# Three low halves move from GpSimd to VectorE, and the second gate's broadcast moves behind the router

**Trace summary.** How to read it: one execution, slowest core, us unless ns; L and a number is a source line. 1 busy time by engine, 2 the same in 40 slices (tenths; PEclk the granted TensorE clock), 3 DMA queues, 4 the chain that set the end, 5 groups by cost and what they waited for, 6 DMA issues and landing times.

```text
span 545.7 us, 8638 instructions
## 1 busy us (share of the span) xinstructions
PE 442.5 (81%) x3433; PEld 308.3 (57%) x3433; DVE 248.7 (46%) x606; ACT 164.4 (30%) x314; POOL 125.8 (23%) x112
## 2 busy tenths in 40 slices
PE   2659999999999885998599899999684756669683
PEld 0339999878889563897498665444331231313131
DVE  2250581357728729668723745545512232323023
ACT  4044444552845356516117111111100010100013
POOL 3018997642460008237700000000000000000000
PEclk9969999999999998699698699999986888969898
DMA  7989956526657987515649559999999999996982
GB/s 289 411 220 354 314 158 202 182 78 250 214 188 276 335 323 241 182 58 224 258 184 397 229 223 337 413 406 412 389 424 424 421 422 421 425 422 265 428 331 82
DMA packets 53791, 161.14 MB, mean 295 GB/s; under 512 B 5769, under 2 KB 31474, under 8 KB 41714
## 3 DMA queue, kind: packets, MB, share of 16 engines
q1 hardware_dynamic: 53040, 159.44, 77.1%
q10 hardware_dynamic: 642, 1.08, 0.5%
q0 software_dynamic: 64, 0.02, 0.0%
HBM read 159.47 MB, written 1.05 MB: 294 GB/s over the span
## 4 chain that ended last, share of the span: by engine, by line
PE 57%; DMA 21%; DVE 12%; SPq 4%; ACT 3%; issue 2%; ACTq 0%; DVEq 0%
PE bank L1743 21%; PE bank L2115 13%; DMA ring<-in_w_expert_up_dram 6%; DMA ring<-in_w_ada_dram 4%; DMA extra<-in_w_expert_up_dram 4%; DMA fifth<-in_w_expert_up_dram 4%; DMA ring<-in_w_expert_down_dram 3%; PE bank L2004 3%; PE bank L2132 3%; PE bank L2081 2%; PE bank L1714 2%; DVE diag L1425 2%; PE bank L1843 1%; DVE probs L1296 1%; SPq L629 1%
## 5 line engine op out<-in xcount | busy, mean ns | idle before, releaser
L524 POOL TENSOR_TENSOR ring_lo<-ring,whi 128x512 fp32r<-128x512 f32 x88 | 116.7, 1362 | 142.4 <-ACT whi L793 142.3
L2115 PE MATMUL bank<-ring,xgT 128*32 128x512 f32 (+2 forms) x352 | 79.0, 643 | 23.7 <-DMA ring<-in_w_expert_up_dram 11.0
L2115 PEld LDWEIGHTS bank<-ring,xgT 128*32 128x32 f32 (+1 forms) x352 | 25.2, 128 | 76.1 <-issue 73.8
L2132 PE MATMUL bank<-ring,aT 128*32 128x512 f32 (+1 forms) x88 | 36.0, 682 | 21.4 <-DMA more<-in_w_expert_down_dram 19.9
L2115 PE MATMUL bank<-extra,xgT 128*32 128x512 f32 (+2 forms) x112 | 49.0, 597 | 0.0
L793 ACT ACTIVATE whi<-ring 128x2048 fp32r<-128x2048 f32 (+1 forms) x25 | 46.2, 1860 | 5.7 <-DMA ring<-in_w_in_dram 5.6
L1743 PE MATMUL bank<-whi,hThi 128*128 128x256 f32 (+1 forms) x144 | 41.9, 291 | 5.5 <-DVE ring_lo L1171 5.5
L1620 DVE SCALAR_TENSOR_TENSOR thg<-thg,bank 128x256 f32<-128x256 f32 x10 | 4.2, 421 | 86.3 <-ACT thg L1015 86.3
L1743 PE MATMUL bank<-ring_lo,hThi 128*128 128x256 f32 (+1 forms) x144 | 41.6, 289 | 0.0
L1743 PE MATMUL bank<-whi,hTlo 128*128 128x256 f32 (+1 forms) x144 | 41.6, 289 | 0.0
L2115 PE MATMUL bank<-fifth,xgT 128*32 128x512 f32 (+1 forms) x80 | 39.6, 654 | 0.0
(11 more groups left out here) (364 smaller groups left out, 1043.7 us busy)
## 6 DMA issues: line engine op xcount, KB each, us to landing
ring<-in_w_ada_dram SPq DMA_DIRECT2D x24, 1024.0 KB, 9.7
ring<-in_w_expert_gate_dram SPq DMA_DIRECT2D x21, 1024.0 KB, 11.3
ring<-in_w_expert_up_dram SPq DMA_DIRECT2D x21, 1024.0 KB, 13.3
ring<-in_w_in_dram SPq DMA_DIRECT2D x16, 1024.0 KB, 9.2
more<-in_w_expert_down_dram SPq DMA_DIRECT2D x14, 1024.0 KB, 15.5
ring<-in_w_expert_down_dram SPq DMA_DIRECT2D x9, 1024.0 KB, 15.4
extra<-in_w_expert_down_dram SPq DMA_DIRECT2D x7, 1024.0 KB, 12.6
extra<-in_w_expert_gate_dram SPq DMA_DIRECT2D x6, 1024.0 KB, 10.2
```

The source lines that it names most:

```text
L524: ins = eng.tensor_tensor(lo[:, w], chunk(kind, n)[:, w], hi[:, w].bitcast(F32), ALU.subtract)
L2115: ins = pe.matmul(bank[2 + pb][rows_of, part.start * FF:part.stop * FF], xgT[d % 2][:, k, pb * P + j * width:pb * P + (j + 1) * width], pa ...
L2132: ins = pe.matmul(bank[4 + half][rows_of, :], aT[u % 2][:, t, rows_of], down_slot(first + j)[:, t, half * 512:half * 512 + 512], start=(t ...
```

**Old kernel.**

- device time: 545.25 us, median of 3 runs (542.47 to 545.46)
- profiled execution: 547.54 us, its span 545.7 us
- TensorE matmuls busy: 442.5 us (81%)
- VectorE busy: 248.7 us (46%)
- ScalarE busy: 164.4 us (30%)
- GpSimd busy: 125.8 us (23%)
- the chain that ended last, by engine: TensorE 57%, DMA 21%, VectorE 12%
- low half of a whole chunk by VectorE at 228.74 us: 2.29 us
- low half, a quarter of a chunk, by GpSimd: 1.362 us, mean of 88
- granted TensorE clock, 268.4 to 278 us: 0.69
- granted TensorE clock, 278 to 285 us: 1.00
- granted TensorE clock, 304 to 310 us: 0.60
- DMA share and rate, 382 to 532 us: 0.97, 398 GB/s

**Task.**

```python
def token_mixer(h, ...):
    ...
    merged = g_a * (o_a @ w_up_a) + g_b * (o_b @ w_up_b)   # (256, 1024)
    return merged @ w_out                                  # w_out: (1024, 1024)

def reference(x, c, ...):
    mod = cond @ w_ada[l] + b_ada[l]
    sh1, sc1, gt1, sh2, sc2, gt2 = jnp.split(mod[:, None, :], 6, axis=-1)
    h = rms_norm(x, g_norm1[l]) * (1.0 + sc1) + sh1
    x = x + gt1 * token_mixer(h, ...)
    h = rms_norm(x, g_norm2[l]) * (1.0 + sc2) + sh2
    x = x + gt2 * hier_moe(h, ...)     # router, then 2 of 32 experts per token
    return rms_norm(x, g_final)
```

**Modification.** The low halves of `upb` 1, `out` 0 and `out` 1 are computed by VectorE, no longer by GpSimd, as whole chunks or parts of one; the low half of `upa` 1, already VectorE's, moves between merging steps too. ScalarE makes the high half of `out` 0 one step earlier. `diag2` is built after VectorE has added the second output product. The broadcasts `gb2` and `gb3`, and ScalarE's copies of them, come after the router's products. TensorE's filling matmuls there become eight narrow ones in place of three wide ones. SyncE's issues of expert weights that waited on `gb3` wait on `out1`, and the down weights of expert 2 are issued last.

```diff
@@ -125,8 +125,8 @@
     o += [("PVb1", act), ("adt4", dve)] + score("dsa", 1) + [("ada5", dve)] + turn("dsa", 0) + [("adt5", dve), ("PVa0", dve)]
     o += turn("dsa", 1) + [("PVa1", dve), ("gb0", act), ("gb1", act)]
     o += [("up0", dve), ("up1", dve), ("rsh", dve)] + [(f"up{n}", dve) for n in range(2, KD)]
-    o += [("out0", dve), ("gb2", act), ("out1", dve), ("gb3", act), ("x1T0", act), ("out2", dve), ("x1T1", act)]
-    o += [("out3", dve), ("x1T2", act), ("x1T3", act), ("rt0", dve), ("rt1", dve), ("pos", dve), ("counts", dve)]
+    o += [("out0", dve), ("out1", dve), ("x1T0", act), ("out2", dve), ("x1T1", act), ("out3", dve), ("x1T2", act), ("x1T3", act)]
+    o += [("rt0", dve), ("rt1", dve), ("gb2", act), ("gb3", act), ("pos", dve), ("counts", dve)]
     return o
 
 
@@ -173,7 +173,7 @@
 
 def by_pool(kind, n):
 
-    return kind != "upa" and (kind, n) != ("win", 0)
+    return kind != "upa" and (kind, n) not in (("win", 0), ("upb", 1), ("out", 0), ("out", 1))
 
 
 def layer_kernel(nc, x, c, positions, w_ada, b_ada, g_norm1, w_in, g_kv_latent, w_kv_up, pe_cmp_k,
@@ -513,16 +513,17 @@
         def user(kind, n):
             return CHUNKS[CHUNK_AT[kind, n]][0]
 
-        def low_part(eng, kind, n):
+        def low_part(eng, kind, n, first=0, last=4):
 
             eng.wait_ge(whi_ready, SPLITS.index((kind, n)) + 1)
             hi, lo = split_part(kind, n)
-            wd = WINC[n][1] - WINC[n][0] if kind == "win" else CH
-            step = KD * wd // 4 if by_pool(kind, n) else KD * wd
-            for at in range(0, KD * wd, step):
-                w = slice(at, at + step)
+            quarter = KD * (WINC[n][1] - WINC[n][0] if kind == "win" else CH) // 4
+            per = 1 if by_pool(kind, n) else last - first
+            for at in range(first, last, per):
+                w = slice(at * quarter, (at + per) * quarter)
                 ins = eng.tensor_tensor(lo[:, w], chunk(kind, n)[:, w], hi[:, w].bitcast(F32), ALU.subtract)
-            ins.then_inc(wlo_pool if by_pool(kind, n) else wlo_dve, 1)
+            if last == 4:
+                ins.then_inc(wlo_pool if by_pool(kind, n) else wlo_dve, 1)
 
         def chunk_source(kind, n):
             if kind == "ada":
@@ -640,8 +641,7 @@
                 sp.wait_ge(mT_lo, KD)
                 gate_and_up(1, expert(1))
                 downs(1, expert(1))
-                made(sp, "gb3")
-                downs(2, expert(2))
+                made(sp, "out1")
                 gate_and_up(2, expert(2))
                 gate_and_up(3, expert(3))
                 made(sp, "out3")
@@ -649,6 +649,8 @@
                 gate_and_up(5, expert(5))
                 made(sp, "rt1")
                 downs(3, expert(3))
+                made(sp, "gb3")
+                downs(2, expert(2))
 
                 def last_downs():
 
@@ -961,15 +963,12 @@
                 for t in range(KD):
                     act.wait_ge(mT_sum, t + 1)
                     act.activation(mThi[:, t, :], mT[:, t, :], ACT.Copy).then_inc(mT_hi, 1)
-                    if t == 4:
-                        high_part("out", 0)
-                        high_part("out", 1)
+                    if t in (3, 4):
+                        high_part("out", t - 3)
                 made(act, "up7")
                 high_part("out", 2)
                 high_part("out", 3)
-                copy_out("gb2", gt2bc[:, 0:512], bank_of("gb2")[:, :])
                 x1_squares(0)
-                copy_out("gb3", gt2bc[:, 512:], bank_of("gb3")[:, :])
                 x1_squares(1)
                 x1_turned(0)
                 x1_squares(2)
@@ -986,6 +985,8 @@
                 act.wait_ge(rms_ready, 3)
                 for m in range(M):
                     act.activation(by_blocks(x1hi, m), by_rows(x1, m), ACT.Copy, scale=tiny[:, 4 + m:5 + m]).then_inc(hi_ready, 1)
+                for n in range(2):
+                    copy_out(f"gb{n + 2}", gt2bc[:, n * 512:n * 512 + 512], bank_of(f"gb{n + 2}")[:, :])
                 act.wait_ge(rt_shift, 1)
                 act.activation(r4[:, 1, :, :], r4[:, 0, :, :], ACT.Exp).then_inc(rt_exp, 1)
                 act.wait_ge(rt_shift, 2)
@@ -1396,7 +1397,6 @@
                 settle()
                 dve.tensor_reduce(wshs[:, :], wsh[:, :, :].rearrange("p k n -> p n k"), AX, ALU.add).then_inc(shift_ready, 1)
                 pv_a_low(1)
-                low_part(dve, "upa", 1)
 
                 def merged_low(t):
                     dve.wait_ge(mT_hi, t + 1)
@@ -1418,12 +1418,14 @@
                     dve.tensor_tensor(mT[:, t, :], mT[:, t, :], tmp_up[:, t % 2, :], ALU.add).then_inc(mT_sum, 1)
                     if t > 0:
                         merged_low(t - 1)
+                    if t < 2:
+                        low_part(dve, ("upa", "upb")[t], 1)
+                    if t in (4, 5):
+                        low_part(dve, "out", 0, 2 * (t - 4), 2 * (t - 4) + 2)
+                    if t == 6:
+                        low_part(dve, "out", 1, 0, 1)
                 merged_low(KD - 1)
-                drained(dve, "adt5")
-                dve.wait_ge(mT_lo, KD)
-                for k in range(KD):
-                    ins = dve.tensor_scalar(diag2[:, k * P:(k + 1) * P], ident[:, :], modT[:, 40 + k:41 + k], None, ALU.mult)
-                ins.then_inc(diag_ready, 1)
+                low_part(dve, "out", 1, 1, 4)
 
                 drained(dve, "gb1")
                 dve.wait_ge(x_again, 16)
@@ -1435,6 +1437,12 @@
                                          gt1bc[:, n * CH:(n + 1) * CH].unsqueeze(1).to_broadcast([P, M, CH]), ALU.mult))
                     settle()
                     drain_done(dve.tensor_tensor(xv, xv, xr[:, :, n * CH:(n + 1) * CH], ALU.add))
+                    if n == 1:
+                        drained(dve, "adt5")
+                        dve.wait_ge(mT_lo, KD)
+                        for k in range(KD):
+                            ins = dve.tensor_scalar(diag2[:, k * P:(k + 1) * P], ident[:, :], modT[:, 40 + k:41 + k], None, ALU.mult)
+                        ins.then_inc(diag_ready, 1)
 
                 dve.wait_ge(squares, 3)
                 do(dve.tensor_reduce(tiny[:, 4:4 + M], tiny[:, 8:16].rearrange("p (m n) -> p m n", m=M), AX, ALU.add))
@@ -2012,10 +2020,6 @@
                         ins = cross(b[:, m * CH:(m + 1) * CH], lambda k: [v[:, k, m * P:(m + 1) * P] for v in (mThi, mTlo)],
                                     lambda k: [v[:, k, :] for v in w], (lambda k: pe.wait_ge(mT_lo, k + 1)) if n + m == 0 else None)
                     done(ins)
-                    if n < 2:
-                        pe.wait_ge(diag_ready, 2)
-                        b = begin(f"gb{n + 2}")
-                        done(pe.matmul(b[:, :], ones[:, :], diag2[:, n * 512:n * 512 + 512], start=True, stop=True))
                     if n > 0:
                         drained(pe, f"out{n - 1}")
                         turn_x(f"x1T{n - 1}", n - 1, x1)
@@ -2037,13 +2041,17 @@
                 drained(pe, "x1T3")
                 for m in range(M):
                     done(router(m, range(6, KD)))
+                pe.wait_ge(diag_ready, 2)
+                for n in range(2):
+                    b = begin(f"gb{n + 2}")
+                    done(pe.matmul(b[:, :], ones[:, :], diag2[:, n * 512:n * 512 + 512], start=True, stop=True))
+
                 def stay_warm(times):
 
                     for _ in range(times):
-                        pe.matmul(bank[7][:, :], ident[:, :], gt2bc[:, 0:512], start=True, stop=True)
-
-                drained(pe, "gb2")
-                stay_warm(3)
+                        pe.matmul(bank[4][:, 0:P], ident[:, :], ones[:, :], start=True, stop=True)
+
+                stay_warm(8)
 
                 pe.wait_ge(sel_ready, 1)
                 b = begin("pos")
@@ -2062,6 +2070,7 @@
 
                 def first_gathers():
 
+                    drained(pe, "gb3")
                     pe.wait_ge(pick_ready, 1)
                     for n, (src, ready, m) in enumerate((s, w, m) for s, w in ((x1hi, hi_ready), (x1lo, lo_ready)) for m in range(M)):
                         pe.wait_ge(ready, m + 1)
```

**Forecast.** TensorE and its feeding bound about 165 to 382 us, then streamed expert weights. Savings of 12.5 us plus about 1 us, less about 0.5 us, leave 13 us: 532.2 us, range 528.5 to 536.5.

**After the run.** New time over old: 0.9754, so faster.

The changed kernel takes 531.61 us, median of 4 runs (530.62 to 533.70), against 545.36 us for the kernel before in the same comparison (542.47 to 550.42). The ratio is 0.9754 with a 95% interval of 0.9715 to 0.9793, so it is 13.75 us faster.

What follows compares the result with a forecast made beforehand.

Steps and rivals of the forecast that it cites:

- The main cause: Around the output product, TensorE's longest wait is for the second gate's diagonal, built inside GpSimd's low-half run: 6.3 us.
- Where the diagonal went: Diagonal and broadcasts were to move behind the router, where TensorE runs dummy matmuls and waits anyway.
- What the low halves bring: Three halves go to VectorE, taking GpSimd out of the merging stage; TensorE's wait for merged low halves was 1.5 us.
- slips: Other delays of the first output product, put at about 1 us of saving.
- The fit into the gaps: Merging steps need about 1.6 us of VectorE per 2.9 us, so halves of 2.29 us should fit.
- The way to a loss that the prediction named: Longer merging steps, GpSimd late for products three and four, half-clock gathers: 548 us; slower by over 1% had chance 0.03.
- The sum: Waits, broadcasts and slow second output product make 12.5 us, plus about 1 us for slips.
- The term that was wrong: A shorter warm-up before the routing products may keep the clock low for the gathers, costing about 0.5 us.
- Reaching the end: Time won around the output product should reach the end nearly whole, as the weight stream waits on buffers TensorE frees.

**Why the prediction was right.**

The forecast was 532.2 us (528.5 to 536.5), and 531.61 us was measured. The ratio's interval stands for 11.3 to 15.5 us saved, so a miss of only 0.6 us is partly luck. Its points in turn:

**The main cause, as forecast in kind.** Before, VectorE built the second gate's diagonal in 9.74 us while GpSimd worked on low halves, and TensorE, which works in order, stood 6.3 us before the broadcast that needed it. With diagonal and broadcasts alone moved behind that work, the kernel took 534.55 us against 545.4: 10.85 of the 13.75 us. The cause of the slow diagonal is GpSimd running beside it. With the low halves alone moved, the diagonal took 9.89 us and the kernel 544.8 us; when GpSimd was also held back until the diagonal was built, the diagonal took 1.66 us and the kernel 532.53 us, with both broadcasts still between the products.

**Where the diagonal went.** The prediction has diagonal and broadcasts move behind the router. Only the broadcasts do. The diagonal is built after VectorE's second addition to `x`, when GpSimd has only its last quarter to do, and takes 2.69 us, for which nothing waits. The place matters: with the broadcasts late but the diagonal built early, beside GpSimd, it took 10.04 us, VectorE's first addition came late, TensorE's transposes waited 3.7 us for it, and the kernel took 538.12 us.

**What the low halves bring.** The prediction wrote as if taking GpSimd out of the merging stage and moving the broadcasts were one step. They are two. The low halves alone gave 544.8 us, where no gain can be measured, and 2.15 us in the trace from the first merging product to the first weights freed by the expert products. They remove the last merging steps' delay, 1.5 us of waiting in the first output product and its slips. They don't speed up the diagonal, because GpSimd's two remaining halves slide under it, and TensorE waits 7.9 us for it in place of 6.3. With the diagonal and the broadcasts already moved they take the kernel from 534.55 to 531.61 us, though the intervals of the two ratios overlap, and bring 2.26 us in the same stretch of the trace.

**The fit into the gaps held.** VectorE's parts took 2.29, 1.22 and 1.75 us. The eight merging products with what lies between them ended 25.0 us after their start (227.93 to 252.96 us), as before. No output product waited for GpSimd's two halves, which ended at 267.64 us, 3.5 us before the fourth product began. The way to a loss that the prediction named, with longer merging steps and GpSimd late, did not happen.

**The sum.** The waits (6.3 + 1.5 us), the broadcasts (2.07 + 0.86) and the slow second product (7.53 - 5.75 = 1.78) make 12.5 us, and 1 us was allowed for slips, 13.5 in all. From the first merging product to the last addition to `x` the traces show 62.93 us before and 48.96 us after, 13.97 less, which leaves 1.46 us for the slips. The long wait, part of the broadcasts and the slow second product are one loss. While TensorE stood before the broadcast its granted clock fell to 0.52 (264 to 268.4 us), and over the broadcast and the second product it was 0.69. Where GpSimd was held back and TensorE did not wait, the broadcast took 0.86 us in place of 2.07 and the second product 5.75 us in place of 7.53. So the wait cost 6.3 + 1.21 + 1.78 = 9.3 us, the largest part of what was won. The two broadcasts themselves cost 1.72 us, and by just that the kernel with GpSimd held back is longer than the changed one up to the last addition (50.68 and 48.96 us).

**The term that was wrong.** The prediction took off 0.5 us because a shorter run of filling matmuls might leave the clock low for the gathers. From the last addition to `x` to the end of the first expert products, the three kernels traced with the narrow filling took 30.80 us (the changed one), 30.15 and 30.18 us, and the three with the wide one 30.59 us (the one before), 30.30 and 30.14 us. So the filling makes no difference that these traces show, and the term measured 0.21 us, less than their scatter. The clock had been low in the gathers of the kernel before too, with the wide filling. This is one of its windows: us, then busy time with count for TensorE, weight load, VectorE, ScalarE and GpSimd, granted clock, DMA share, GB/s.

```profile
307.00:309.00 2.00, 2.00 (x11) 2.00 (x11) 1.89 (x7) 0.00 (x0) 0.00 (x0) 0.50 0.42 176
```

In the changed kernel's profiled execution the clock was full in the gathers and fell behind them, so that the first expert products took 8.04 us in place of 7.06. These are its windows, with the same columns.

```profile
291.00:293.00 2.00, 0.98 (x8) 1.01 (x9) 1.97 (x4) 0.00 (x0) 0.00 (x0) 1.00 1.06 446
293.00:295.00 2.00, 1.65 (x12) 1.17 (x11) 1.84 (x8) 0.52 (x2) 0.00 (x0) 1.00 0.96 406
...
297.00:299.00 2.00, 2.00 (x14) 1.85 (x14) 1.17 (x7) 0.89 (x2) 0.00 (x0) 0.80 0.04 8
299.00:301.00 2.00, 2.00 (x12) 1.21 (x12) 1.31 (x3) 0.00 (x0) 0.00 (x0) 0.50 0.00 0
301.00:303.00 2.00, 2.00 (x20) 1.24 (x18) 0.97 (x2) 0.00 (x0) 0.00 (x0) 0.85 0.00 0
```

At 0.50 the engine runs at 1.2 GHz, at 1.00 at 2.4 GHz. It had waited 1.1 us before the gathers and 0.7 us within them, and the clock stood at 0.50 afterwards. In the kernel with only diagonal and broadcasts moved, the same waits stood in the trace, and there the gathers were the slow ones (3.33 us, and 3.37 in the kernel before) and the first expert products took 7.06 us. The total moved by 0.65 us between the two. What decides between them isn't shown.

**Reaching the end.** The forecast that time won here reaches the end nearly whole held: from the first merging product to the first weights freed by the expert products the trace is 13.76 us shorter, and the medians differ by 13.75 us. That they agree so closely is chance, given the interval of 11.3 to 15.5 us.

**What to carry to other kernels.**

When an in-order engine waits for a row of tiny operations that seem far too slow, look at what the neighbouring engine does in that very stretch, not in the stage as a whole: moving the neighbour's earlier work away brought no gain that could be measured, and one wait that kept its later work out of 1.7 us then brought 12.3 us between the medians, 10.6 us of it in the trace of the stage. Either keep GpSimd out of the stretch in which VectorE makes what TensorE needs next, or move that work, and the product that needs it, behind GpSimd's; here each cured the same loss (532.53 and 534.55 us against 544.8 and 545.4). Moving the product but not the work left 538.12 us. Judge such parts by a stage of the trace when a streamed tail scatters by 2 us or more.

**What the runs showed of the hardware.**

Small VectorE operations beside GpSimd's ran at GpSimd's pace, one for one. With the low halves alone moved, the eight of the diagonal took 9.89 us beside eight of GpSimd's that took 9.96 us; alone such an operation takes 0.27 to 0.29 us, beside them 1.30 us. Its inputs are `ident` and a column of `modT`, both in SBUF. Not every operation suffers, as VectorE's timeline of the kernel before shows, with GpSimd busy from 248.36 to 269.5 us:

```profile
245.60 0.43 DVE L1418 TENSOR_TENSOR mT<-mT,tmp_up 128x256 f32<-128x256 f32 x1
245.94 0.42 DVE L1403 TENSOR_TENSOR mTlo<-mT,mThi 128x256 fp32r<-128x256 f32 x1
247.69 0.42 DVE L1414 SCALAR_TENSOR_TENSOR mT<-gT,bank 128x256 f32<-128x256 f32 x1 [1.33 <-PE bank L2004]
...
248.48 1.46 DVE L1418 TENSOR_TENSOR mT<-mT,tmp_up 128x256 f32<-128x256 f32 x1
249.86 1.51 DVE L1403 TENSOR_TENSOR mTlo<-mT,mThi 128x256 fp32r<-128x256 f32 x1
251.29 0.41 DVE L1414 SCALAR_TENSOR_TENSOR mT<-gT,bank 128x256 f32<-128x256 f32 x1
```

With both inputs in SBUF the operation goes from 0.42 us to 1.46 and 1.51 us here, and to 0.73 us at the least while GpSimd is busy. With one input in a bank of PSUM (L1414) it stays at 0.41 us beside GpSimd. The addition to `x` shows the same pair in the changed kernel: 0.69 us from a bank and 1.42 us from two SBUF inputs while GpSimd runs, 0.69 and 0.69 us when it doesn't.

The Trainium skill, on the page "SBUF — State Buffer", section "Who interferes with whom", says that a VectorE instruction with two SBUF inputs, against a GpSimd one that reads SBUF, or one in a two-port mode that `tensor_scalar` can enter, shares a port pair with GpSimd as an exclusive lock, and that one with at most one SBUF input outside those modes does not contend. The traces agree: 0.42 against 1.46 and 1.51 us for two inputs, 0.42 and 0.41 us for one, and 0.27 against 1.30 us for the `tensor_scalar` of the diagonal, whose mode no trace shows.
